# A transformer layer on one core: bias rows built in 128 partitions and written later, and a new order of the first loads

### What is the reference?

```python
D_MODEL = 1024; SEQ = 512; CHUNK = 64; LOOKBACK_CHUNKS = 8
N_HEADS_A = 8; REL_CLIP = 128

c_act = jax.nn.silu(c)
mod = c_act @ ada_w[l] + ada_b[l]                      # 1024 x 6144
sh1, sc1, g1, sh2, sc2, g2 = jnp.split(mod, 6, axis=-1)
h = modulate(rms_norm(x, mix_norm_g[l]), sh1, sc1)
x = x + g1[:, None, :] * hybrid_mixer(h, w_in[l], ...)  # z = h @ w_in comes first
h = modulate(rms_norm(x, ffn_norm_g[l]), sh2, sc2)
x = x + g2[:, None, :] * moe_ffn(h, ...)
...
# in the band attention of the 8 A heads; rel_table: (8, 257)
rel = qi + pad - kj
bias = rel_table[:, jnp.clip(rel, -REL_CLIP, REL_CLIP) + REL_CLIP]
s = jnp.einsum('bhqd,bhkd->bhqk', qn, kn) * scale + bias
```

### What was edited?

- The bias rows shrink from 640 to 384 elements. The table is loaded broadcast to 128 partitions by SyncE (behind the modulation biases), GpSimd builds the rows in all 128 partitions, and SyncE writes them (1.5 MB) to DRAM after `w_in` piece 5 has been asked for. Before, the write of 2560 KB took 57.3 us from its issue to its landing, and GpSimd asked for it as soon as six columns of `HT` were ready.
- Only the last 256 columns of each head's bias tile are read back; the first 256 are a constant, which GpSimd fills in.
- SyncE loads the 128x128 identity first and the other constants behind x. The first two `ada_w` pieces go ahead of x.
- VectorE sums piece 0 before it takes the reciprocals of the norms; TensorE takes piece 1 before it turns x.

```diff
-EXT = 640
+EXT = 384
-        ext_dram = nc.dram_tensor("bias_rows", (HA, P, EXT), f32).ap()
+        ext_dram = nc.dram_tensor("bias_rows", (P, HA, EXT), f32).ap()
-        tabr = R_G[0:HA, 4096:4096 + NTAB]
-        extr = R_G[0:HA, 4608:4608 + EXT]
+        TABS = R_G[:, 1024:1024 + HA * NTAB].rearrange("p (h n) -> p h n", h=HA)
+        EXTS = R_G[:, 4096:4096 + HA * EXT].rearrange("p (h n) -> p h n", h=HA)
...
 # SyncE
-            sp.dma_start(cst[:, :], a["consts"]).then_inc(s_cst, 16)
-            for t in range(NT):
-                sp.dma_start(X[:, t, :], a["x"][P * t:P * (t + 1), :]).then_inc(s_x[t], 16)
+            sp.dma_start(cst[:, 0:P], a["consts"][:, 0:P]).then_inc(s_id, 16)
...
-            for u in range(8):
+            def first_ada(u):
                 sp.dma_start(AF[u], ada_step(u)).then_inc(s_af[u], 16)
+
+            for u in range(2):
+                first_ada(u)
+            for t in range(NT):
+                sp.dma_start(X[:, t, :], a["x"][P * t:P * (t + 1), :]).then_inc(s_x[t], 16)
+            sp.dma_start(cst[:, P:C_N], a["consts"][:, P:C_N]).then_inc(s_cst, 16)
+            for u in range(2, 8):
+                first_ada(u)
...
             sp.dma_start(GN, a["ffn_norm_g"].rearrange("(o d) -> o d", o=1).to_broadcast([P, D])).then_inc(s_gn, 16)
+            sp.dma_start(TABS.rearrange("p h n -> p (h n)"), a["rel_bias"].rearrange("(o h) n -> o (h n)", o=1)
+                         .to_broadcast([P, HA * NTAB])).then_inc(s_tab, 16)
             for g in range(4):
                 for u in range(8 + 4 * g, 12 + 4 * g):
                     if u >= 10:
                         load_ada(u)
                 load_w(2 + g)
 
+            sp.wait_ge(s_ext, 3)
+            sp.dma_start(ext_dram, EXTS).then_inc(s_extw, 16)
             sp.wait_ge(s_acc, 22)
             sp.wait_ge(s_extw, 16)
-
-            sp.dma_start(T4[:, 0:HA, :], bass.AP(ext_dram.tensor, P - 1, [[EXT - 1, P], [P * EXT, HA], [1, S]]))\
-                .then_inc(s_t4, 16)
+            sp.dma_start(T4[:, 0:HA, S - 2 * P:S], bass.AP(
+                ext_dram.tensor, P - 1, [[HA * EXT - 1, P], [EXT, HA], [1, 2 * P]])).then_inc(s_t4, 16)
...
 # GpSimd
-            pool.memset(extr[:, :], 0.0).then_inc(s_pch, 1)
             pool.wait_ge(s_tab, 16)
-            pool.wait_ge(s_pch, 2)
-
-            pool.tensor_copy(extr[:, 383:383 + 2 * REL], tabr[:, NTAB - 1:0:-1]).then_inc(s_ext, 1)
-            pool.tensor_copy(extr[:, 0:383], bc(tabr[:, NTAB - 1:NTAB], [HA, 383])).then_inc(s_ext, 1)
-            pool.wait_ge(s_ext, 2)
-            pool.wait_ge(s_hm, 6)
-            pool.dma_start(ext_dram, bc(extr[:, :].unsqueeze(1), [HA, P, EXT])).then_inc(s_extw, 16)
+            pool.tensor_copy(EXTS[:, :, P - 1:EXT - 1], TABS[:, :, NTAB - 1:0:-1]).then_inc(s_ext, 1)
+            pool.tensor_copy(EXTS[:, :, 0:P - 1], bc(TABS[:, :, NTAB - 1:NTAB], [P, HA, P - 1])).then_inc(s_ext, 1)
+            pool.tensor_copy(EXTS[:, :, EXT - 1:EXT], TABS[:, :, 0:1]).then_inc(s_ext, 1)
+            pool.wait_ge(s_acc, 22)
+            pool.tensor_copy(T4[:, 0:HA, 0:S - 2 * P], bc(TABS[:, :, NTAB - 1:NTAB], [P, HA, S - 2 * P]))\
+                .then_inc(s_t4f, 1)
...
 # ScalarE
+            act.wait_ge(s_cst, 16)
             act.activation(ssx[:, 4:8], ssx[:, 0:4], ACT.Sqrt, scale=1.0 / D, bias=cst[:, C_SC:C_SC + 1])\
                 .then_inc(s_ssx, 1)
-            act.dma_start(tabr[:, :], a["rel_bias"]).then_inc(s_tab, 16)
...
             act.wait_ge(s_extw, 16)
+            act.wait_ge(s_t4f, 1)
...
 # VectorE
+            dve.wait_ge(s_cact, 2)
+            ada_sum(BY_DVE[0])
             dve.wait_ge(s_ssx, 1)
             dve.reciprocal(ssx[:, 8:12], ssx[:, 4:8]).then_inc(s_rx, 1)
-            dve.wait_ge(s_cact, 2)
-            for u in BY_DVE:
+            for u in BY_DVE[1:]:
                 ada_sum(u)
...
 # TensorE
-            pe.wait_ge(s_cst, 16)
+            pe.wait_ge(s_id, 16)
...
+            ada_by_feature(PE_ORDER[0])
             turn_row(0)
             turn_row(1)
-            ada_by_feature(PE_ORDER[0])
             turn_row(2)
             turn_row(3)
+            pe.wait_ge(s_cst, 16)
             for u in PE_ORDER[1:]:
                 ada_by_feature(u)
```

More of the change, by code:

```diff
@@ L210, in build @@
             "cst_loaded", "rows_loaded", "gain_loaded", "qk_gains_loaded", "small_loaded", "table_loaded"))
+        s_id = sem("identity_loaded")
         s_x = [sem(f"x_loaded{t}") for t in range(NT)]
@@ L215, in build @@
             "rows_turned", "first_ada_done", "mod_columns_ready", "h_ready_dve", "h_ready_act"))
-        s_modb, s_wf, s_ext, s_extw, s_t4, s_t4c = map(sem, (
-            "mod_bias_loaded", "wf_loaded", "ext_built", "ext_written", "bias_tiles_loaded", "causal_loaded"))
+        s_modb, s_wf, s_ext, s_extw, s_t4, s_t4c, s_t4f = map(sem, (
+            "mod_bias_loaded", "wf_loaded", "ext_built", "ext_written", "bias_tiles_loaded", "causal_loaded",
+            "far_bias_filled"))
         s_ada = [sem(f"ada_loaded{b}") for b in range(2)]
@@ L449, in _ @@
             pool.memset(QS[:, :, 1, :, DH:DH + 1], 1.0).then_inc(s_pch, 1)
-            pool.wait_ge(s_pch, 4)
+            pool.wait_ge(s_pch, 3)
             def stage(i, b, mixer):
```

### What did one profiled run look like?

One profiled execution on the slowest core, in us unless ns is written; L12 is line 12 of the kernel. 1 busy time (PEld: TensorE's weight loads), 2 busy tenths in 40 slices (PEclk: granted clock), 3 DMA queues, 4 the chain that ended last, 5 costly groups with the idle time before them and its releaser, 6 DMA issues.

```text
span 1495.0 us, 16946 instructions
## 1 busy us (share of the span) xinstructions
PE 1411.4 (94%) x4809; PEld 739.8 (49%) x4809; DVE 536.7 (36%) x1408; ACT 222.3 (15%) x506; POOL 217.5 (15%) x237
## 2 busy tenths in 40 slices
PE   5938999999999999989999999999999999999996
PEld 4524444444788444444454445444445444455443
DVE  3406472500565223463333333333333333333332
ACT  4000000110555011200111111111111111111110
POOL 0000000000220000001222222222222222222222
PEclk9958999999999999999999999999999999999999
DMA  9864661221100220508999999999999999999992
GB/s 298 266 122 147 232 225 57 67 102 56 57 0 0 113 92 28 197 13 294 325 316 310 320 314 310 315 325 316 319 311 297 311 297 305 315 308 297 310 300 68
DMA packets 230412, 323.54 MB, mean 216 GB/s; under 512 B 20042, under 2 KB 188018, under 8 KB 230386
## 3 DMA queue, kind: packets, MB, share of 16 engines
q1 hardware_dynamic: 207440, 284.68, 56.7%
q0 software_dynamic: 21488, 36.25, 10.7%
q10 hardware_dynamic: 1458, 2.27, 0.4%
HBM read 321.02 MB, written 42.99 MB: 243 GB/s over the span
## 4 chain that ended last, share of the span: by engine, by line
PE 80%; DMA 10%; DVE 4%; another core or an unknown queue 4%; SPq 1%; issue 1%; ACT 0%; POOL 0%; DVEq 0%; POOLq 0%; ACTq 0%
PE PS L1424 29%; PE PS L1166 15%; PE PS L1440 13%; DMA R_Z<-w_up_e 7%; PE PS L1295 4%; PE PS L1324 4%; PE PS L1414 3%; DVE R_A L745 2%; PE PS L1228 2%; PE PS L1334 2%; PE PS L1204 2%; PE PS L1216 1%; DMA R_T<-ada_w 1%; DMA R_Z<-ada_w 1%
## 5 line engine op out<-in xcount | busy, mean ns | idle before, releaser
L1424 PE MATMUL PS<-R_Z,R_G 128*128 128x512 f32 x1104 | 486.3, 593 | 3.8 <-DMA R_Z<-w_up_e 3.7
L1424 PEld LDWEIGHTS PS<-R_Z,R_G 128*128 128x128 f32 x1104 | 208.6, 190 | 270.9 <-issue 255.7
L1166 PE MATMUL PS<-R_W,R_HT 128*128 128x512 f32 x640 | 277.4, 595 | 1.1 <-DVE R_HT L768 1.1
L1440 PE MATMUL PS<-R_Z,R_G 128*128 128x512 f32 x552 | 255.6, 606 | 0.6 <-issue 0.6
L1166 PEld LDWEIGHTS PS<-R_W,R_HT 128*128 128x128 f32 x640 | 122.3, 191 | 153.1 <-issue 151.8
L503 POOL DMA_INDIRECT out<-R_G,ridx x69 | 109.3, 1583 | 599.8 <-issue 569.2
L1039 DVE TENSOR_TENSOR R_G<-R_G,PS 128x256 f32<-128x256 f32 x69 | 29.1, 421 | 445.8 <-ACT R_G L686 445.8
L1440 PEld LDWEIGHTS PS<-R_Z,R_G 128*128 128x128 f32 x552 | 99.9, 191 | 100.8 <-issue 100.7
L691 ACT ACTIVATE R_G<-PS 128x256 f32<-128x256 f32 x69 | 26.5, 384 | 710.8 <-PE PS L1431 694.3
L1049 DVE SCALAR_TENSOR_TENSOR R_G<-PS,slx,MOD 128x512 f32<-128x512 f32 x138 | 103.6, 750 | 52.7 <-PE PS L1440 46.7
L491 POOL DMA_INDIRECT R_G<-h_rows,gidx x73 | 76.0, 1041 | 99.1 <-DVE slx L1027 52.4
(11 more groups left out here) (209 smaller groups left out, 969.3 us busy)
## 6 DMA issues: line engine op xcount, KB each, us to landing
R_Z<-w_gate_e SPq DMA_DIRECT2D x69, 1024.0 KB, 8.2
R_Z<-w_up_e SPq DMA_DIRECT2D x69, 1024.0 KB, 11.9
R_Z<-w_down_e SPq DMA_DIRECT2D x69, 1024.0 KB, 12.8
R_W<-w_in SPq DMA_DIRECT2D x10, 2048.0 KB, 8.5
R_T<-ada_w SPq DMA_DIRECT2D x18, 1024.0 KB, 7.2
R_Z<-ada_w SPq DMA_DIRECT2D x6, 1024.0 KB, 16.2
R_Z<-w_out SPq DMA_DIRECT2D x1, 4096.0 KB, 12.8
bias_rows<-R_G POOLq DMA_DIRECT2D x1, 2560.0 KB, 57.3
```

What stands on the lines that cost most here:

```text
L1166: ins = mm(PS[:, t, :], HT[:, k, P * t:P * t + P], WR[:, b, k, :], start=k == 0, stop=k == KD - 1)
L1424: ins = mm(PS[:, b, :], XT[:, b, k, :], WGU[b][:, k, :], start=k == 0, stop=k == KD - 1)
L1440: ins = mm(PS[:, 2 + half, :], AT[:, b, k, :], WDN[b][:, k, 512 * half:512 * half + 512], start=k == 0, stop=k == 1)
```

### How long did it take before?

| | us |
|---|---|
| time, median of 3 runs | 1493.64 (1493.2 to 1497.81) |
| span of the profiled execution, first to last instruction (no other time is recorded for it) | 1495.0 |
| TensorE busy with matmuls | 1411.4 (94% of the span) |
| VectorE busy | 536.7 |
| ScalarE busy | 222.3 |
| GpSimd busy | 217.5 |
| mean granted TensorE clock | 0.982 of full speed |

### What did the forecast say?

The prediction took TensorE to bound the kernel, with one long wait before the first `spread`. Its sum was 1493.6 - 32.1 (wait) - 1.0 (quicker `spread`) = 1460.5 us, range 1456 to 1467 us.

### Did it help?

Change in run time: -2.2%.

| | before | after |
|---|---|---|
| median, us | 1494.07 (1493.2 to 1497.81, 4 runs) | 1462.34 (1461.97 to 1463.32, 4 runs) |
| span of the profiled execution, us | 1495.0 | 1460.0 |
| mean granted TensorE clock | 0.982 | 0.994 |

The ratio is 0.9781, with a 95% interval of 0.9767 to 0.9794: 31.7 us or 2.2% faster. The prediction was 1460.5 us, with a range of 1456 to 1467.

What follows compares the result with a forecast made beforehand.

Steps and rivals of the forecast that it cites:

- The main cause: Between `forget` and first `spread`: the early bias-row write out of 8 partitions delays `ada_w` loads, making TensorE wait 32.1 us.
- holds up the engines that the loads share: At the early bias-row write, 57.3 us long: its 8 source partitions hold up the engines shared with the `ada_w` loads.
- delayed nothing: Late write, read back and GpSimd's fill: they fall where nothing waits for the bias before the attention stage; no cost counted.
- The wait of 32.1 us goes wholly: Before the first `spread`: pieces 10 and 11 land by about 72 us, summed by about 80, saving 32.1 us.
- The 3 us that the prediction allowed for the new 1 MB broadcast: In the loads' queue, in place of the early write: the 1 MB broadcast costs the loads some 3 us.
- 1 us from a quicker `spread`: First `spread`, 3.78 us at a lowered clock: less idle time before it saves up to 1.9 us, 1 counted.
- The start gives nothing: At the start: VectorE's chain hangs on `ada_w` piece 5, behind the same bytes in the new order; gain 0.
- The other side named in the prediction: `ada_w` loads stuck behind their own broadcasts: wait stays, new broadcast adds 3 to 5 us, 1498 us; chance of slower 0.03.

Runs made afterwards that it cites:

- the bias part alone: The changed kernel with the start put back as before: constants and x ahead of all `ada_w` pieces, reciprocals before the first sum; 1465.65 us, ratio 0.9809.

### Why the prediction held, and which step of it missed

In what follows TensorE's steps are `project` (the product with a piece of `w_in`), `forget` (a product of 8 columns behind the first `project`) and `spread` (adding VectorE's sums of the `ada_w` pieces over the partitions).

**The main cause, predicted and shown.** The kernel before wrote its bias rows, 2.5 MB, out of 8 adjacent partitions at 50.7 us, just ahead of the loads of `ada_w` pieces 10 and 11, which were asked for from 53.9 us on. The write took 57.3 us, and from 66 to 84 us the DMA engines were half busy at 83 GB/s; the pieces came when it had ended; TensorE stood still for 32.1 us. Without this write the wait is gone and the kernel takes 1462.3 us in place of 1494.1. Adding only such a write to the changed kernel brings the time back to 1496.8 us (kernel before, run again beside it: 1496.4) and the wait to 29.5 us. The same bytes, at the same time and through the same queue, but out of 128 partitions, leave the kernel at 1463.9 us and make no wait. Out of 8 adjacent partitions but through ScalarE's hardware queue, the wait is 26.8 us again (one run, 1490.4 us).

**Why 8 partitions were so slow, not predicted.** The prediction said only that the write "holds up the engines that the loads share". With the added write out of 8 partitions that lie 12 apart, in as many packets (1040), the write took 27.5 us and the kernel 1465.6 us; with 8 side by side 57.5 us and 1496.8 us. In both the engines are half busy once the earlier loads are through, but they move about 200 GB/s in the one and about 80 in the other. The Trainium skill, "DMA: Bandwidth & Descriptors", section "Why a DMA increments its semaphore by 16 and not by 1", says that a DMA goes to at most as many engines as the largest number up to 16 that divides its slowest dimension, 8 for 8 rows; the trace agrees: from 66 to 84 us, in the kernel before, the write's queue took 41.8% of the time of sixteen engines and the loads' queue 8.4%, together that of eight. The Trainium skill, "SBUF — State Buffer", section "Door 1: The DMA port swizzle", puts partitions 0 to 3 on one port of 27.2 GB/s and 4 to 7 on another, and the eight rows 12 apart on eight different ports; for 2.62 MB through two ports that is an estimate of 48 us by that page. The 57.5 us and 45.6 GB/s measured (2.62 MB / 57.5 us) are of that size; the ports themselves are seen in no trace here. That a loaded piece lands only when its share on the slow engines has landed is my reading of the rows; that it is there 1 to 5 us after the write ends is shown by three writes that ended at 86.9, 108.0 and 236.5 us, and the pieces waited for, in use at 92.2, 110.3 and 237.3 us (the kernel before with shorter rows, the kernel before, and the kernel before with the write moved late). It holds for the rows 12 apart too: the write ended at 78.6 us, the first piece was in use at 81.4, and the sums were done only 0.5 us before `spread` began. So what the distance of the rows buys is the shorter write; some hold-up stays.

**Which part of the change does it.** Shorter rows alone, or a later write alone, bring only some of the gain. With only the rows cut to 0.6 of the bytes the write took 36.7 us, the wait was 14.5 us and the time 1476.7 us; the packets in the trace fell to 0.68, so this does not show which of the two the time goes with. With only the write moved behind the sums the wait of 32 us was gone, but the write took 56.5 us again, `w_in` piece 5 came only at its end, `project` waited 24.8 us and the median was 1490.8 us. The source in 128 partitions is enough by itself to end the wait: even early and with all 2.5 MB, added to the changed kernel, such a write landed in 17.1 us and `spread` did not wait. In the changed kernel the late write of 1.5 MB landed in 13.1 us and delayed nothing, as predicted: SyncE waited 12.5 us for it, but the next piece of `w_in` was due only at 209.0 us, when its buffer came free.

**The wait of 32.1 us goes wholly: right.** The pieces were predicted for 72 us and the sums for 80 us, before the end of `forget`; the sum of piece 10 began at 68.5 us, the second was done at 76.4, and `forget` ended at 85.2. The 3 us that the prediction allowed for the new 1 MB broadcast is measured by no run of its own; with the broadcast in the queue the pieces were in use at 68.5 and 72.4 us.

**1 us from a quicker `spread`: wrong.** This is the step of the sum that failed. The prediction took the clock, lowered in the `spread` behind the wait, to be partly a result of the wait. `spread` took 3.76 us after the change and 3.78 before. Below are stretches of the changed kernel; the columns are the stretch in us, its length, the busy time (and instructions) of PE, PEld, DVE, ACT and POOL, the granted clock, the DMA share and GB/s. The granted clock falls to 0.5, the lower of its two levels (1.2 GHz of 2.4), while TensorE is busy with `forget`, whose matmuls have 8 columns, and with no idle time before it.

```profile
74.00:78.00 4.00, 4.00 (x24) 2.80 (x22) 2.27 (x5) 1.66 (x2) 0.00 (x0) 1.00 0.13 14
78.00:82.00 4.00, 4.00 (x34) 4.00 (x33) 0.00 (x0) 0.22 (x1) 0.00 (x0) 0.87 0.99 368
82.00:85.20 3.20, 3.20 (x17) 3.20 (x17) 0.00 (x0) 0.00 (x0) 0.00 (x0) 0.50 1.07 374
85.20:88.75 3.55, 3.55 (x10) 2.83 (x11) 0.94 (x5) 1.83 (x3) 0.00 (x0) 0.50 1.10 348
88.75:91.00 2.25, 2.25 (x4) 1.01 (x3) 1.81 (x4) 0.00 (x0) 0.00 (x0) 0.50 0.34 109
91.00:93.00 2.00, 2.00 (x6) 0.77 (x5) 1.88 (x5) 0.00 (x0) 0.00 (x0) 0.94 0.00 1
```

In the kernel before it fell in the same place, and stood at 0.50 before the wait began at 86.2 us:

```profile
78.00:82.00 4.00, 4.00 (x36) 4.00 (x35) 0.00 (x0) 0.88 (x1) 0.00 (x0) 0.93 0.51 88
82.00:86.20 4.20, 4.19 (x20) 4.09 (x20) 0.00 (x0) 0.00 (x0) 0.00 (x0) 0.50 0.51 78
```

In the changed kernel the low clock even reaches over the first 2.3 us of the `project` behind it (0.50 from 88.75 to 91.00), which took 28.87 us where it took 27.92 before. So instead of 1 us gained about 1 us is lost there.

**The start gives nothing: off by 1 us.** The first `project` began at 46.91 us after the change, at 47.79 before, and at 47.92 with the bias part alone (that kernel took 1465.7 us, against 1494.5 for the kernel before beside it; so the bias part is the gain, to within some 3 us).

**The sum.** From the rows: 0.9 us at the start, 32.05 us of wait, nothing at `spread`, 0.95 us given back in `project`, so 32.0 us; measured are 31.7 us. The forecast had 33.1: 1 us too much at `spread`, 0.95 us not seen at `project`, and 0.9 us too little at the start. These misses partly cancel, so the total is nearer than its parts deserve: that much is luck. The other side named in the prediction, that the loads were stuck behind their own broadcasts, is out: the changed kernel has all of them and 1 MB more, and no wait.

### What carries over to other kernels?

A DMA out of a few adjacent partitions can cost others as much as itself: here 2.5 MB out of 8 partitions took 57 us and the time of half of the engines, and the loads beside it came late. Look in the DMA view for stretches at half (or another fraction) of the engines with little GB/s, and in SyncE's timeline for issues that take many microseconds (32.9 us here, against 4.26 without the write). Then spread the source over all partitions before you move the write to another time: moved late, the same write made `project` wait 24.8 us. Putting the rows apart is the lesser cure: it halved the write, but the loads were still held up. And count the packets in the trace before you conclude from their number; here two runs that were meant to keep it did not. A clock that is low behind a wait need not have fallen because of the wait: read where it fell.

### What did the runs show that I had not expected?

- Eight source partitions 12 apart wrote 2.5 MB in 27.5 us, eight side by side in 57.5 us, with the same number of packets (1040) and the engines half busy in both traces.
- With next to no other traffic (one 2 MB load) the write out of 8 adjacent partitions was no quicker: 56.5 us against 57.3. That one load took 56 us.
- The granted clock fell to 0.5 in a TensorE stretch without idle time, made of matmuls of 8 columns each with its own weight load, and was back at 0.94 from 91 to 93 us, matmuls of 512 columns having begun again at 88.75 us.
- Issuing a load was slow as well: 32.9 us for `ada_w` piece 11 in the kernel before, and 29.8 us for the next `w_in` piece when the write was added to the changed kernel. What SyncE stood for in these instructions no run shows.
